# Delta rule: a and v turned two chunks at a time by true transposes, each chunk copied to its half

**Trace summary.** How to read it: one execution, slowest core, us unless ns; L and a number is a source line. 1 busy time by engine, 2 the same in 40 slices (tenths; PEclk the granted TensorE clock), 3 DMA queues, 4 the chain that set the end, 5 groups by cost and what they waited for, 6 DMA issues and landing times. The chain is left out here.

```text
span 3882.7 us, 62763 instructions
## 1 busy us (share of the span) xinstructions
PE 3660.2 (94%) x26140; PEld 1929.1 (50%) x26140; DVE 2225.8 (57%) x3847; ACT 1113.9 (29%) x2370; POOL 608.5 (16%) x724
## 2 busy tenths in 40 slices
PE   8999999998989989999988999999899979999998
PEld 4565755676675744545544334333444434333343
DVE  2233333666756644345658666564567878666664
ACT  2343322343443411025641111113253421111113
POOL 4231001211111112100000211110122200211110
PEclk9999999999999999999998999999999989999999
DMA  5101101000000142130038999997311248999996
GB/s 112 28 28 41 29 17 55 18 13 19 17 15 12 36 170 64 18 65 1 1 146 318 353 336 350 334 345 249 109 44 33 98 179 315 352 347 336 344 342 226
DMA packets 267096, 574.22 MB, mean 148 GB/s; under 512 B 49040, under 2 KB 123696, under 8 KB 266816
## 3 DMA queue, kind: packets, MB, share of 16 engines
q1 hardware_dynamic: 249472, 512.54, 37.6%
q0 software_dynamic: 9504, 34.61, 3.9%
q10 hardware_dynamic: 7840, 23.07, 1.6%
HBM read 521.93 MB, written 48.23 MB: 147 GB/s over the span
## 5 line engine op out<-in xcount | busy, mean ns | idle before, releaser
L4364 PE MATMUL bank<-ring,m_hidden_T 128*128 128x512 f32 x1024 | 449.3, 595 | 1.5 <-ACT m_hidden_T L4563 1.5
L4364 PEld LDWEIGHTS bank<-ring,m_hidden_T 128*128 128x128 f32 x1024 | 191.5, 190 | 232.4 <-issue 228.0
L4378 PE MATMUL bank<-ring,m_chosen 128*64 128x512 f32 x832 | 188.7, 595 | 4.0 <-POOL m_chosen L4943 4.0
L1626 PE MATMUL bank<-hnT,first_block 128*128 128x336 f32 (+3 forms) x544 | 183.2, 489 | 7.3 <-PEq L102 7.3
L4378 PE MATMUL bank<-X,m_chosen 128*64 128x512 f32 x832 | 187.4, 592 | 0.0
L4364 PE MATMUL bank<-ring,m_picked_T 128*128 128x512 f32 x384 | 173.1, 608 | 4.4 <-ACT m_picked_T L4545 2.4
L4783 DVE TENSOR_TENSOR m_junk<-bank,m_junk 128x512 f32<-128x512 f32 x26 | 18.0, 692 | 264.9 <-PE bank L4378 264.9
L4558 ACT ACTIVATE m_hidden<-m_junk 128x512 f32<-128x512 f32 x26 | 16.4, 632 | 444.2 <-DVE m_junk L4797 444.2
L1626 PEld LDWEIGHTS bank<-hnT,first_block 128*128 128x128 f32 x544 | 102.6, 194 | 66.4 <-issue 20.4
L3302 PE MATMUL bank<-a_weights,xT 128*128 128x512 f32 x256 | 126.7, 622 | 5.5 <-DMA a_weights<-in_attn_w_o 5.2
L4972 POOL DMA_INDIRECT y_rows<-m_ys,m_tokens x30 | 47.8, 1593 | 489.3 <-issue 403.6
(11 more groups left out here) (679 smaller groups left out, 7602.2 us busy)
## 6 DMA issues: line engine op xcount, KB each, us to landing
ring<-in_moe_w_gate_up SPq DMA_DIRECT2D x90, 2048.0 KB, 9.6
ring<-in_moe_w_down SPq DMA_DIRECT2D x256, 512.0 KB, 4.8
ring<-in_moe_w_gate_up SPq DMA_DIRECT2D x96, 512.0 KB, 8.7
m_second_ring<-in_moe_w_gate_up SPq DMA_DIRECT2D x14, 2048.0 KB, 13.4
first_block<-in_w_in SPq DMA_DIRECT2D x23, 512.0 KB, 4.0
w_block<-in_w_in SPq DMA_DIRECT2D x19, 512.0 KB, 4.3
x_rows<-X ACTq DMA_DIRECT2D x2, 4096.0 KB, 17.5
ring<-y_rows SPq DMA_DIRECT2D x16, 512.0 KB, 9.0
```

The costliest lines, as they stand in the source:

```text
L1626: m = pe.matmul(banks[j][:, 0:n], wb[i % 3][:, d, :], hnT[:, d, col:col + n], start=d == 0, stop=d == KD - 1)
L4364: m = pe.matmul(banks[j][:, :], lhsT[:, (i % 8) * P:(i % 8 + 1) * P], ring[:, i, j, :], start=i % 8 == 0, stop=i % 8 == KD - 1)
L4378: m = pe.matmul(bank[tok[half], :], tokens_(j), weights(j)[:, 512 * half:512 * half + 512], start=j == 0, stop=j == 3)
```

**Old kernel.**

| what | us |
|---|---|
| time, median of 3 runs (lowest to highest) | 3886.05 (3883.24 to 3888.82) |
| profiled execution, its own time | 3884.46 |
| span of the profiled execution | 3882.7 |
| busy: TensorE matmul (PE) | 3660.2 |
| busy: TensorE weight load (PEld) | 1929.1 |
| busy: VectorE (DVE) | 2225.8 |
| busy: ScalarE (ACT) | 1113.9 |
| busy: GpSimd (POOL) | 608.5 |

**Computes.**

```python
def rwkv7_scan(r, w, k, v, a, b):
    def step(S, inp):
        r_t, w_t, k_t, v_t, a_t, b_t = inp
        sa = jnp.einsum('zbhvk,zbhk->zbhv', S, a_t)
        S = (S * w_t[..., None, :] + sa[..., :, None] * b_t[..., None, :]
             + v_t[..., :, None] * k_t[..., None, :])
        return S, jnp.einsum('zbhvk,zbhk->zbhv', S, r_t)
...
    y = rwkv7_scan(hd(_to_dirs(r, r)), hd(_to_dirs(decay[0], decay[1])),
                   hd(_to_dirs(k_mod[0], k_mod[1])), hd(_to_dirs(v, v)),
                   hd(_to_dirs(-kk, -kk)), hd(_to_dirs(kk * alpha[0], kk * alpha[1])))
```

**Patch.** a and r no longer lie beside each other in slots of 128 columns but in blocks of their own, so that two chunks of a are 128 adjacent columns. In place of one matmul with the identity as moving operand for each chunk and direction, which writes 64 rows, there is one transpose for each two chunks and direction, which writes 128 rows: the even chunk in the lower 64, the odd one in the upper 64. Each chunk must then get to the half that its direction uses, so the copies are split by direction and by even and odd chunk: four of 64x256 where a had one of 128x512 and v two of 64x512. Scores read a and r from the two blocks by a two-part access.

```diff
-        SLOTS = NC + 1 + FULL
-        ar = st.sb("rw_ar", [P, 2, SLOTS, P])
-        AR, ar_eye = ([ar[:, 1 - d, s, :] for d in range(2)] for s in (slice(0, NC + 1), slice(NC + 1, SLOTS)))
+        SLOTS = NC + 1
+        ar = st.sb("rw_ar", [P, 2, 2 * SLOTS + FULL, CH])
+        A, R, ar_eye = ([ar[:, d, s, :] for d in range(2)] for s in (
+            slice(0, SLOTS), slice(SLOTS, 2 * SLOTS), slice(2 * SLOTS, 2 * SLOTS + FULL)))
...
+                self.turns = (n + 1) // 2
...
+            def turn(self, d, j):
+
+                return slice(self.first[d] + 2 * j, self.first[d] + min(2 * j + 2, self.n))
+
+            def turned(self, d, j):
+                rows = slice(0, CH * min(2, self.n))
+                return self.bank[2][rows, (self.turns * d + j) * P:(self.turns * d + j + 1) * P]
+
+            def turned_all(self, d, e):
+                return self.bank[2][HALF[e], self.turns * d * P:self.turns * (d + 1) * P].rearrange(
+                    "p (j h t) -> p h j t", h=2, t=CH)
+
+            def every_other(self, tall, e):
+
+                return tall[:, :, e:self.n:2, :]
...
                     x = pe.matmul(L.bank[h][:, i * P:i * P + P], KB[d][HALF[h], L.first[d] + i, :],
-                                  AR[d][HALF[h], L.first[d] + i, :])
+                                  beside(A[d][HALF[h], L.first[d] + i, :], SLOTS * CH))
...
         def a_tensor(pe, G):
             L = Lane(G)
             pe.wait_ge(inv_masked.sem, G + 1)
-            for i in range(L.n):
-                for d in range(2):
-                    x = pe.matmul(L.tall(2)[B_(d), :, i, :], AR[d][:, L.first[d] + i, sa], c["ident"][:, :])
+            for d in range(2):
+                for j in range(L.turns):
+                    x = pe.transpose(L.turned(d, j), A[d][:, L.turn(d, j), :].rearrange("p c t -> p (c t)"), c["ident"][:, :])
             x.then_inc(*a_turned.up())
...
         def v_turn_tensor(pe, G):
             L = Lane(G)
-            pe.wait_ge(a_copied.sem, G + 1)
-            for i in range(L.n):
-                for d in range(2):
-                    at = CH * (L.first[d] + i)
-                    x = pe.matmul(L.tall(2)[K_(d), :, i, :], v[:, at:at + CH], c["ident"][:, :])
+            pe.wait_ge(a_copied.sem, turns_copied(G))
+            for d in range(2):
+                for j in range(L.turns):
+                    chunks = L.turn(d, j)
+                    x = pe.transpose(L.turned(d, j), v[:, CH * chunks.start:CH * chunks.stop], c["ident"][:, :])
             x.then_inc(*v_turned.up())
+
+        def turns_copied(G):
+
+            return 18 * (G // GROUPS) + 2 + 4 * (G % GROUPS)
...
-            pe.wait_ge(v_copied.sem, 2 * G + 2)
+            pe.wait_ge(v_copied.sem, turns_copied(G))
...
         def front_scalar(ac, G):
             L = Lane(G)
             ac.wait_ge(a_turned.sem, G + 1)
-            ac.activation(L.aT, L.tall(2), ACT.Copy).then_inc(*a_copied.up())
+            for d in range(2):
+                for e in range(min(2, L.n)):
+                    ac.activation(L.every_other(L.aT[B_(d)], e), L.turned_all(d, e), ACT.Copy).then_inc(*a_copied.up())
             ac.wait_ge(kb_turned.sem, G + 1)
             for h in range(2):
                 ac.activation(L.KBT[:, h], L.flat(h), ACT.Copy).then_inc(*kb_copied.up())
             ac.wait_ge(v_turned.sem, G + 1)
             for d in range(2):
-                ac.activation(L.VU[K_(d), d], L.tall(2)[K_(d)], ACT.Copy).then_inc(*v_copied.up())
+                for e in range(min(2, L.n)):
+                    ac.activation(L.every_other(L.VU[K_(d), d], e), L.turned_all(d, e), ACT.Copy).then_inc(*v_copied.up())
```

More of the change, by code:

```diff
@@ L1517, in setup_gpsimd @@
             gp.memset(eps[:, :], 64e-5).then_inc(*g.up())
-            gp.memset(ar[:, :, NC + 1:SLOTS, :], 0.0).then_inc(*g.up())
+            gp.memset(ar[:, :, 2 * SLOTS:2 * SLOTS + FULL, :], 0.0).then_inc(*g.up())
             gp.wait_ge(*g.now())
             for d in range(2):
-                gp.tensor_tensor(ar_eye[d][:, :, sr], ar_eye[d][:, :, sr],
+                gp.tensor_tensor(ar_eye[d], ar_eye[d],
                                  eye[:, :].unsqueeze(1).broadcast_to([P, FULL, CH]), ALU.add).then_inc(*g.up())
@@ L1549, in prepare_gpsimd @@
                 gp.wait_ge(grown.sem, 4 * p + 3 + d)
-                gp.tensor_tensor(AR[d][:, :, sr], AR[d][:, :, sr], by_chunk(r[:, :]), ALU.mult).then_inc(*scaled_r.up())
+                gp.tensor_tensor(R[d], R[d], by_chunk(r[:, :]), ALU.mult).then_inc(*scaled_r.up())
         def group_gpsimd(gp, G):
@@ L1735, in powers_tensor @@
                 for h, d in (((1, 0), (0, 1)) if second else ((0, 0), (1, 1))):
-                    x = pe.matmul(L.tall(2)[B_(d), h, i, :], AR[d][HALF[h], L.first[d] + i, sa],
+                    x = pe.matmul(L.tall(2)[B_(d), h, i, :], A[d][HALF[h], L.first[d] + i, :],
                                   KB[d][HALF[h], L.first[d] + i, slot_b(d)])
@@ L2163, in alpha_scalar @@
             ac.wait_ge(excluded.sem, 2 * p + d + 1)
-            ac.activation(AR[d][:, :, sa], by_chunk(excl), ACT.Exp, scale=-DECAY).then_inc(*first_grown.up())
+            ac.activation(A[d], by_chunk(excl), ACT.Exp, scale=-DECAY).then_inc(*first_grown.up())
             ac.wait_ge(first_grown.sem, 2 * p + d + 1)
@@ L2253, in between_scalar @@
                 for d in range(2):
-                    ac.activation(AR[d][:, :, sr], by_chunk(temps(p)[0][2 * d + 1]), ACT.Exp, scale=-DECAY).then_inc(*grown.up())
+                    ac.activation(R[d], by_chunk(temps(p)[0][2 * d + 1]), ACT.Exp, scale=-DECAY).then_inc(*grown.up())
                 ac.wait_ge(padded.sem, 8 * p + 8)
@@ L2379, in qpd_vector @@
                 ve.tensor_tensor(beside(L.Q[:, d], 512, 2), L.wide(2 * d),
-                                 beside(AR[d][:, L.cols(d), sr], (NC + 1 - L.first[d]) * P, 2),
+                                 beside(R[d][:, L.cols(d), :], (SLOTS - L.first[d]) * CH, 2),
                                  ALU.add).then_inc(*qp_ready.up())
@@ L2513, in between_vector @@
                     ve.wait_ge(first_grown.sem, 2 * p + d + 1)
-                    ve.scalar_tensor_tensor(AR[d][:, :, sa], by_chunk(kk), -1.0, AR[d][:, :, sa], ALU.mult,
+                    ve.scalar_tensor_tensor(A[d], by_chunk(kk), -1.0, A[d], ALU.mult,
                                             ALU.mult).then_inc(*built.up())
```

**Estimate beforehand.** The prediction took TensorE's wait for ScalarE's copies in the full groups' fronts as the bound: 8 groups at 0.4 us and 8 at 0.7 make +9 at most, two thirds taken, +6, hence 3892 us (3881 to 3899 eight times in ten).

**Effect.** Change in run time: +0.22%.

| kernel | median us (lowest to highest, runs) | against before, 95% interval |
|---|---|---|
| before | 3885.8 (3882.58 to 3890.58, 18) | |
| after | 3894.15 (3888.29 to 3900.87, 18) | 1.0022 (1.0015 to 1.0028) |

What follows compares the result with a forecast made beforehand.

Steps and rivals of the forecast that it cites:

- which engine sets the end of a group's front: Front of each full group: TensorE's v turn waits for the a copies, which end about 0.35 us later than before.
- the size of the copies: ScalarE's front: a 64x256 copy takes about 0.39 us, four 1.57 us, against 0.60 for a and 1.21 for v before.
- what a transpose saves: TensorE's turns of a and v: four 128-column transposes take about 0.26 us, so each turn gives back some 0.7 us.
- the loss in a full group: Copies of v in 16 full groups: eight 0.4 us later, eight 0.7 us later, +9 us at most.
- The groups of one chunk: Delta-rule stage, groups holding one chunk: their time changes by next to nothing.
- the slack: Later in a group ScalarE idles and may catch up, so two thirds of +9 us were taken: +6 us.
- the rival: Later copies find slack, TensorE sets the pace: 1.4 us times 16 comes off, 3864 us; faster was given 0.17.

**Why the time rose, and what the prediction got right and wrong.**

**The main cause: ScalarE's copies of a and v became eight instructions where there were three, and TensorE waits for that row.** Split copies alone, put into the kernel before, made it 8.2 us slower (3893.62 us). With the transposes kept and the copies back to one for a and two for v, in a run that left a out of the state update and placed v's chunks elsewhere, the kernel took 3876.11 us, 9.4 us under before. With the new layout of a and r alone and its two-part read in the scores no difference showed (ratio 1.0002, 0.9993 to 1.0011).

**The two halves do not add.** Split copies alone at +8.2 us and transposes alone at -9.4 us would make -1.2 us, and the change took +8.4. Two things were seen only where both are present. Four copies of 64x256 take 1.58 us beside the transposes and 1.32 us without them: with a and v 0.52 us more in each of 16 full groups, 8.3 us of ScalarE's time. And the mean granted clock of TensorE was lower, 0.9736, against 0.9755 before, 0.9753 with split copies alone and 0.9755 with the transposes alone. Compared at the same clock the change costs some 4.2 us, so the other half of the 8.4 us goes with the clock. In the trace of the change the clock fell in one of the eight fronts in which TensorE had just stood 1.0 us for a's copies, and there ScalarE's stretch took 4.84 us for 4.18. With the same copies in another order (3893.47 us, mean clock 0.9738) five of these eight grew in this way. With split copies alone, where the longest such wait is 0.8 us, none did. That the wait is what brings the clock down was not tested.

**Right: which engine sets the end of a group's front.** The prediction said that TensorE would have to wait for a's four copies before it could turn v, and then for those of v. The trace after the change has just that, 11.7 and 4.5 us between 720 and 1390 us, and 8.2 us more for the copies of kb, which stand between the two in ScalarE's row. All the while TensorE is busy 14.6 us less over the whole kernel. Its share of 94% before the change did not mean that less work on it would shorten the kernel; at this place, ScalarE's row ended last.

**Right: the size of the copies.** Interpolated between 0.285 us for 64x128 and 0.605 us for 64x512, four copies of 64x256 were put at 1.57 us; they took 1.58. The Trainium skill, "ScalarE: Activation LUTs", section "What ACT_TABLE_LOAD costs", says that ACTIVATEs back to back overlap by about 93 ns. The two copies of kb agree (0.592 us each, 1.08 together: 0.10 overlapped), but those of the change do not: 0.38 us each, one every 0.40. An estimate by that figure of the Trainium skill and this trace's durations, 4 x 0.377 - 3 x 0.093, gives 1.23 us for four, 0.35 us less than they took.

**Wrong in size: what a transpose saves.** Four transposes of 128x128 were put at 0.26 us, 0.064 us each, which is what one of the two passes of an old matmul had been reckoned to take. They took 0.59 us up to the next line's start, so a turn saved 0.44 us and not 0.7. In the trace one of these transposes follows the other after 0.11 us (0.165 after the first), which is the step of an old matmul with both its passes, and in both kernels 0.20 us more pass from the last one to the next line. The prediction had spread these 0.20 us over the passes, and it had priced a transpose, whose stationary block has 128 columns, as a pass over a block of 64. ScalarE therefore began a's copies 0.44 us sooner where 0.65 was reckoned.

**Right in part by luck: the loss in a full group.** The prediction had v copied 0.4 us later in the eight groups with a gap ahead of v's copies and 0.7 us later in the other eight, 9 us at most. Measured at the end of the front it is 0.44 and 0.69 us, 9.0 us together. But ScalarE's row grew by 0.88 and 1.13 us where 1.0 and 1.3 had been reckoned, and it started 0.44 us sooner and not 0.65: errors of 0.1 to 0.2 us that nearly cancel. The groups of one chunk, put at next to nothing, gained 0.34 us each.

**Not shown: the slack. Left out: the clock.** A third of the 9 us was struck off for later idle time in which ScalarE could catch up, which gave 6 us. Between the first and the second full group of a pair of heads nothing was caught up: the period grew by the whole 0.69 us. Yet at the same granted clock the change costs only some 4.2 us (3.8 us between the two profiled executions) and not 9.0. The gain of the groups of one chunk is 1.4 us of the difference; where the rest was made up is open. The prediction had no term for the clock, which goes with the other half of the 8.4 us. That 3892 us was forecast and 3894.15 came is therefore luck in part: the path was right, and the errors on it lie on both sides.

**Not borne out: the rival.** It had TensorE's saved work come off in full, 1.4 us in each of 16 groups, and 3864 us. With the copies left unsplit the kernel took 3876.11 us, 9.4 us under before, about 0.6 a group. Two turns save 0.88 us a group and not 1.4, which is 14 us, and TensorE then waited 4.5 us for the copies of kb in eight of the groups, where it had not waited before.

**What to carry to other kernels.**

Where one engine produces and another evacuates, count the instructions of the evacuation before celebrating fewer on the producer: a wider, cheaper producer that lands data in the wrong half or order can turn one large copy into several small ones on the row that the producer waits for next. Here a copy of a quarter of the data (64x256 for 128x512) took 0.38 us for 0.60. Look for the wait that ends last in that stretch rather than for the busiest engine, and try the two halves of such a change separately and together: here they were worth -9.4 and +8.2 us alone, and +8.4 us together. Compare the granted clock of the two kernels as well, over all executions and not in the profiled one alone.

**What was not expected of the hardware.**

- The same copies of 64x256 on ScalarE take 1.58 us for four in the change, one every 0.40 us, and 1.32 us for four in the run of split copies alone, although each lasts nearly as long (median 0.377 and 0.367 us). The short step, 0.28 us, appeared only between two copies in a row that read the same 64 partitions and write the same 64; where both changed in that run it was 0.39 us, and keeping the written half alone (the change) or the read half alone (3893.47 us, 1.59 us for four) did not bring it.
- Transposes of 128x128 float32 blocks followed each other after 0.11 us, as long as one matmul of the kernel before with both its passes over a 64-column block. Those of 64x128 blocks (kb) started in pairs 0.06 us apart, 0.03 us each: 3.5 times as long for twice the block.
- The mean granted clock was lower only with the transposes and the split copies together (0.9736 and, in another order of the copies, 0.9738, against 0.9753 to 0.9755 in all other kernels here). The executions show the price: some 4.2 us between equal kernels for 0.002 of the mean clock, an estimate from a line fitted to the 102 executions whose clock is on record, 2.1 us for each 0.001.
